# u from unsplit f32 products, S5 buffers moved, and output tables built in the weight rings

**Profile.** The page is one execution under the profiler, slowest core; times in us unless marked ns, Lnnn a source line. Parts: engine busy times, 40 slices in busy tenths (PEclk is TensorE's granted clock), DMA queues, the critical chain, the costliest instruction groups (busy, mean ns, idle before and its releaser), DMA issues.

```text
span 595.4 us, 9330 instructions; the slowest of 8 cores (583.2 to 595.4 us)
## 1 busy us (share of the span) xinstructions
PE 516.8 (87%) x3492; PEld 479.7 (81%) x3492; DVE 443.8 (75%) x802; ACT 256.9 (43%) x462; POOL 223.3 (38%) x190
## 2 busy tenths in 40 slices
PE   1999699896685889882998999998999999999993
PEld 0884279895674778771998999998999999999993
DVE  0889999996999898983125767664798888886563
ACT  4424820002242432111174656445686666657540
POOL 2000899900977570020015735001634444440111
PEclk9999889999699799996998899999999999999998
DMA  7995613489612135797347556442667677767731
GB/s 168 302 293 207 241 36 92 107 169 220 203 38 71 37 107 157 222 152 164 105 133 221 161 158 206 151 128 72 193 220 241 217 225 221 220 212 215 231 121 57
DMA packets 33884, 99.67 MB, mean 167 GB/s; under 512 B 4912, under 2 KB 11312, under 8 KB 33712
## 3 DMA queue, kind: packets, MB, share of 16 engines
q1 hardware_dynamic: 28048, 92.14, 49.9%
q10 hardware_dynamic: 4752, 3.79, 3.5%
q0 software_dynamic: 1040, 3.15, 2.9%
HBM read 93.40 MB, written 5.67 MB: 166 GB/s over the span
## 4 chain that ended last, share of the span: by engine, by line
PE 56%; DVE 21%; DMA 12%; issue 4%; ACT 4%; POOL 1%; ACTq 1%; SPq 0%; DVEq 0%; POOLq 0%
PE bank L491 18%; PE bank L494 9%; PE bank L527 6%; PE bank L481 5%; PE bank L483 5%; PE bank L482 5%; DMA M<-scratch_L 4%; DMA WR<-W_all 3%; PE bank L549 3%; DMA XS<-xT 2%; DMA scratch_U<-UB 2%; DVE WLO L1167 2%; PE bank L620 1%; DMA scratch_L<-LL 1%; PE bank L777 1%
## 5 line engine op out<-in xcount | busy, mean ns | idle before, releaser
L1167 DVE TENSOR_TENSOR WLO<-WR,WHI 128x1024 fp32r<-128x1024 f32 x102 | 129.1, 1270 | 10.4 <-ACT WHI L881 10.3
L881 ACT ACTIVATE WHI<-WR 128x1024 fp32r<-128x1024 f32 x102 | 106.6, 1051 | 29.1 <-DMA WR<-W_all 12.3
L527 PE MATMUL bank<-XF,WR 128*128 128x208 f32 (+1 forms) x512 | 100.6, 351 | 5.8 <-DVE TG L1453 4.8
L491 PE MATMUL bank<-HNP,WHI 128*128 128x416 f32 x352 | 104.3, 366 | 0.0
L527 PEld LDWEIGHTS bank<-XF,WR 128*128 128x128 f32 x512 | 93.3, 196 | 9.6 <-issue 9.2
L494 PE MATMUL bank<-HNP,WLO 128*128 128x208 f32 x352 | 84.1, 258 | 0.0
L494 PEld LDWEIGHTS bank<-HNP,WLO 128*128 128x128 f32 x352 | 67.0, 190 | 0.0
L452 POOL TENSOR_TENSOR SUMS<-SUMS,SQS 128x208 f32<-128x208 f32 x20 | 28.6, 1429 | 100.8 <-ACT SQS L967 100.8
L491 PEld LDWEIGHTS bank<-HNP,WHI 128*128 128x128 f32 x352 | 63.1, 188 | 0.3
L349 POOL TENSOR_TENSOR AC<-UP,RB 128x208 f32<-128x208 f32 x22 | 33.1, 1503 | 55.9 <-DVE UP L1517 55.9
L491 PE MATMUL bank<-ACTP,WHI 128*128 128x416 f32 x176 | 52.6, 367 | 0.0
(11 more groups left out here) (255 smaller groups left out, 1235.5 us busy)
## 6 DMA issues: line engine op xcount, KB each, us to landing
WR<-W_all SPq DMA_DIRECT2D x150, 512.0 KB, 4.4
XS<-xT SPq DMA_DIRECT2D x8, 513.0 KB, 6.5
scratch_U<-UB ACTq DMA_DIRECT2D x32, 115.0 KB, 5.5
U<-scratch_U SPq DMA_DIRECT2D x4, 920.0 KB, 9.2
M<-scratch_L POOLq DMA_DIRECT2D x8, 256.0 KB, 14.2
MEM<-memT SPq DMA_DIRECT2D x4, 256.0 KB, 5.6
scratch_L<-LL POOLq DMA_DIRECT2D x1, 1024.0 KB, 8.4
XR<-xT SPq DMA_DIRECT2D x1, 832.0 KB, 14.3
```

The lines of the kernel that those rows point to most:

```text
L491: return mm(out[:, 0:2 * OWN], w[0], x.rearrange("p h t -> p (h t)"), start=first, stop=last)
L527: last = mm(bank(r)[:, 0:width], WR[n % RAWS][:, c * P:(c + 1) * P], x(k), start=k == 0, stop=k == len(cols) - 1)
L881: return nc.scalar.activation(out, in_, ACT.Copy, scale=scale)
L1167: return V.tensor_tensor(out, full, part.bitcast(F32), ALU.subtract)
```

**Starting point.**

- time before, median of 3: 595.57 us (592.78 to 597.83)
- profiled execution, its own time: 597.33 us
- its span, slowest core: 595.4 us
- busy: TensorE, VectorE, ScalarE, GpSimd: 516.8, 443.8, 256.9, 223.3 us
- first and last start of an own-column product of u, then the first conv product: 80.84 us, and 130.72 us
- TensorE idle ahead of the column sums of x (L583), waiting for XACC: 5.5 us
- busy 93 to 134 us: TensorE, VectorE, GpSimd: 38.95, 40.09, 25.65 us
- busy 150 to 180 us: TensorE, VectorE, GpSimd: 22.85, 29.69, 25.55 us
- busy 180 to 218 us: TensorE, VectorE, GpSimd: 27.29, 34.81, 27.46 us
- TensorE idle in wait for M: 24.8 us

**Reference program.**

```python
proj = jnp.einsum("bld,de->ble", xn, w_in)
u_s5, x_c, gate_b, gate_c, g = jnp.split(proj, ...)
u = u_s5.astype(f32).reshape(bsz, L, S5_GROUPS, S5_GROUP)
y = (s5_direction(u, ..., reverse=False) + s5_direction(u, ..., reverse=True))
# s5_direction: bu = B_bar u;  h_t = A_bar h_(t-1) + bu;  y = Re(C h)
y = jax.nn.gelu(y.reshape(bsz, L, D_S5) + s5_d * u_s5)
s5_out = (y @ w_glu_a) * jax.nn.sigmoid(y @ w_glu_b)
merged = gates[..., :D_MODEL] * s5_out + gates[..., D_MODEL:] * conv_out
```

**Change tried.** The u slots join WHOLE, so ScalarE and VectorE no longer split them, and the 816 other columns of x are kept once in f32 (XO) in place of a rounded part and a rest (RH, RL). VT, SWAP and TERMS get places outside UB, so three waits for the stores of UB go. The rings WHI and WLO hold nothing before the GLU, so GpSimd may build the W tables that lie there without waiting for the u products; it builds eight tables ahead of its first fold (two before) and 14 in all (10 before), VectorE two (six before).

```diff
-EARLY_RING, RING = 3, 4
+RING = 4
-WHOLE = [... if s in ("keys", "values", "conv", "gate", "co")]
+WHOLE = [... if s in ("keys", "values", "u", "conv", "gate", "co")]
-W_POOL, W_VECTOR = (0, 1, 8, 9, 10, 11, 12, 13, 14, 15), range(2, 8)
+W_FIRST = 8
+W_POOL, W_VECTOR = (0, 1, 2, 3, 4, 5, 6, 7, 8, 9, 12, 13, 14, 15), (10, 11)
-    RH, RL = at("RH", 53.75, [KT, REST], F32R), at("RL", 79.25, [KT, REST], F32R)
+    XO = at("XO", 53.75, [KT, REST])
-    CUTW = at("CUTW", 155.75, [QUAD, NPOW, GP])
+    CUTW = at("CUTW", 215, [QUAD, NPOW, GP])
-    VT = [at(f"VT{n}", 142 + 2 * n, ...
-    SWAP = [at(f"SWAP{n}", 146 + 1.625 * n, ...
-    TERMS = [at(f"TERMS{n}", 149.25 + 3.25 * n, ...
+    VT = [at(f"VT{n}", 194 + 2 * n, ...
+    SWAP = [at(f"SWAP{n}", 202.5 + 1.625 * n, ...
+    TERMS = [at(f"TERMS{n}", kb, ...) for n, kb in enumerate((75.5, 206.5))]
 # SyncE, x_load
-                sp.wait_ge(S("x_lo"), k - 1)
+                sp.wait_ge(S("x_hi"), 2 * (k - 1))
                 sp.wait_ge(S("x_sq"), k - 1)
 # GpSimd
-            if b in range(2, 12):
-                pool.wait_ge(res, RES0["conv"])
-            if i == 0:
-                pool.wait_ge(S("u_stored1"), 32 * P // GP)
-        w_table(W_POOL[0])
-        w_table(W_POOL[1])
+        for b in W_POOL[0:W_FIRST]:
+            w_table(b)
         pool.wait_ge(S("fold_powers"), 1)
         for i in range(NQ):
             fold_turned(i)
-            if i % 2:
-                w_table(W_POOL[2 + i // 2])
+            if i % 2 and W_FIRST + i // 2 < len(W_POOL):
+                w_table(W_POOL[W_FIRST + i // 2])
 # TensorE, u slots
-            if m == 0:
-                pe.wait_ge(S("x_lo"), KT)
-                dense(n, r + 1 + i, ALL, lambda k: (RH[:, k, cols], RL[:, k, cols]), HALF)
+                whole(n, r + 1 + i, ALL, lambda k: XO[:, k, cols], HALF)
 # ScalarE
-            copy(RH[:, k], XS[k % 2][:, HALO:], gain).then_inc(S("x_hi"), 1)
+            copy(XO[:, k], XS[k % 2][:, HALO:], gain).then_inc(S("x_hi"), 1)
-                act.wait_ge(S("u_stored0"), 32 * P // GP)
+                act.wait_ge(S("v_made"), NQ // 2 + V_POOL)
+                act.wait_ge(S("v_bwd"), NQ // 2 - V_POOL)
 # VectorE
-            dve.wait_ge(S("x_hi"), 2 * k + 2)
-            stt(RL[:, k], XS[k % 2][:, HALO:], ..., RH[:, k].bitcast(F32), ALU.mult, ALU.subtract)
-            if i == 0:
-                dve.wait_ge(S("u_stored1"), 32 * P // GP)
```

More of the change, by code:

```diff
@@ L82 @@
 DOWN_TILES = [(t // FT, t % FT) for t in range(8 * 22)]
-WHOLE = [n for s, c, _ in STAGES for n in range(SLOT0[s], SLOT0[s] + c) if s in ("keys", "values", "conv", "gate", "co")]
+WHOLE = [n for s, c, _ in STAGES for n in range(SLOT0[s], SLOT0[s] + c)
+         if s in ("keys", "values", "u", "conv", "gate", "co")]
 SPLIT = [n for n in range(SLOTS) if n not in WHOLE]
@@ L110, in ring @@
 def ring(n):
[L112 to L115, removed]
+    i = NTH[n]
+    return i % RING, SPLIT[i - RING] if i >= RING else None
 def slot_end(n):
@@ L187, in build @@
     S1, S2 = at("S1", 105.5, [GD]), at("S2", 105.75, [GD])
-    VT = [at(f"VT{n}", 142 + 2 * n, [QUAD * P]) for n in range(2)]
-    SWAP = [at(f"SWAP{n}", 146 + 1.625 * n, [QUAD, SEGS, SEG]) for n in range(2)]
-    TERMS = [at(f"TERMS{n}", 149.25 + 3.25 * n, [QUAD, SEGS, 2, SEG]) for n in range(2)]
+    VT = [at(f"VT{n}", 194 + 2 * n, [QUAD * P]) for n in range(2)]
+    SWAP = [at(f"SWAP{n}", 202.5 + 1.625 * n, [QUAD, SEGS, SEG]) for n in range(2)]
+    TERMS = [at(f"TERMS{n}", kb, [QUAD, SEGS, 2, SEG]) for n, kb in enumerate((75.5, 206.5))]
     LL, SKIP = at("LL", 120.5, [LAGS + 1, IN_BAND, GP]), at("SKIP", 181, [IN_BAND, GP])
@@ L279, in weights @@
                 sp.wait_ge(wlo, NTH[last] + 1)
-            if last in WHOLE or 0 <= last - SLOT0["u"] < HT:
+            if last in WHOLE:
                 name, count = slot_end(last)
@@ L420, in _ @@
             v_table(q)
-        pool.wait_ge(S("x_lo"), KT)
+        pool.wait_ge(S("x_sq"), KT)
         pool.wait_ge(S("x_root"), 3)
@@ L1308, in x_tile @@
         def x_tile(k):
-            dve.wait_ge(S("x_hi"), 2 * k + 2)
-            stt(RL[:, k], XS[k % 2][:, HALO:], gains[:, 0, k:k + 1], RH[:, k].bitcast(F32), ALU.mult, ALU.subtract
-                ).then_inc(S("x_lo"), 1)
             if k:
```

**Predicted.** TensorE was taken to bound the u slots and VectorE the states stage behind them. Terms of 3 - 5 - 9 = -11 us gave 584.6 us, taken as 586 for possibly late GpSimd tables, range 578 to 594.

**Effect.** The kernel now needs 1.4% less time.

The changed kernel took 586.91 us, median of 4 executions (586.88 to 588.12). The kernel before took 596.7 us beside it, median of 4 (592.78 to 601.8). The ratio is 0.9855, with a 95% interval of 0.9808 to 0.9902. All ratios here go by executions in the fast state alone, so the one of 601.8 us is left out of it. The median of the other three is 595.57 us, so the gain is 8.7 us. The forecast was 586 us.

What follows compares the result with a forecast made beforehand.

Steps and rivals of the forecast that it cites:

- the sum of 584.6: Whole kernel: u slots +3, folds' wait -5, VectorE's tables -9, together -11 us, giving 584.6 us.
- late tables on GpSimd: Start of the folds: GpSimd may end its tables late and hold the first folds, so 586 in place of 584.6 us.
- 9 of the 15.6 us of four tables: States stage: VectorE builds four tables fewer, near 3.9 us each; 9 us counted, as TensorE, ScalarE and GpSimd then bound.
- the folds no longer wait for the stores: minus 5: Near the states stage's start: the stores of UB keep their 12.65 us, but the folds stop waiting, 5 us less.
- 3 - 5 = -2: First fold: u slots ending 3 us later, less 5 us of waiting for the stores.
- six more tables fit into GpSimd's idle time: GpSimd ahead of its folds: six additional early tables, about 25 us, fit its idle 29.7 us.
- end 3 us later: u slots, net: slower products less the returns from UB waits and earlier x, 3 us later.
- The x chain: Ahead of the u slots: x arrives sooner without RL, taking about 4 of TensorE's 5.5 us wait for XACC.
- 9 less 2: u slots: 64 plain f32 products cost 9 us more, while 2 us of waits for UB go.
- a shift of the stage carries to the end: From the scan on: the round trip through M follows the states stage, so a shift there carries to the end.
- its first term: u slots on TensorE: 0.70 us per plain f32 product against 0.56 for three f32r records, 9 us more, net 3 later.
- the rival of the prediction: Ticks or loads hold the states stage: 3 us return against 9 lost in u slots, 600 us; slower by over 1%: 0.06.

**Why the prediction was right, and where a step of it missed.**

The forecast was 586 us against 586.91 us measured, and on the chip of that measurement the size and the sign held. That the two numbers lie so near is in part luck. The terms of the forecast gave 11 us less at the end of the states stage, and 6.25 us less were measured there (at the first product of the lags, which follow it). Another 4.3 us came behind that point, which no term had counted, and the forecast had been raised from the sum of 584.6 to 586 for late tables on GpSimd, which did not come late. The main cause of the gain is the table split: four of VectorE's six W tables went to GpSimd, out of the eight ticks of the states stage that VectorE bounded. With that split undone and all else of the change kept, cores at full clock took 584.6 us against 580.1 (means on one chip, each with a spread of 4 to 5 us), and in the traces the stretch from the first fold to the lags took 75.2 us against 64.5, that from the last copy of u to the lags 87.6 against 82.3. In the trace of the first chip the tick of the fourth pair of folds shrank from 13.17 to 7.54 us, with VectorE now waiting for ScalarE. The prediction had counted 9 of the 15.6 us of four tables for it. The four ticks that lost a table lost 6.9 us, and from the first fold to the lags the two traces differ by 71.8 - 65.2 = 6.6 us. The mechanism was right and the term too large: 5.6 us of it lie in the fourth tick, the one of the four that also holds a long conv step on VectorE, and the other three together became only 1.3 us shorter. Nor are these 5.6 us all table. The conv step's last two instructions took 2.85 us beside a GpSimd table before and 0.91 us without one after, and TensorE no longer waits 6.04 us there, after which it had been granted 0.50, its level of 1.2 GHz.

The step that failed is "the folds no longer wait for the stores: minus 5". The first fold came 0.95 us earlier, at 148.85 us, where 3 - 5 = -2 was forecast, and it came even that much earlier only because the u slots ended sooner than forecast. The wait was gone, and another stood in its place: the chain of powers ER and EI, which the first fold also needs, took 16 us, from the last copy of u to its last step, where it had taken 11.1. GpSimd finished its seventh early table and built its eighth beside it, and small products of VectorE took up to 1.38 us in place of 0.22. The prediction checked that six more tables fit into GpSimd's idle time. It did not ask what VectorE did in that time; its caution named only late tables, and GpSimd was in fact done at 138.85 us, 9.7 us before it could fold. Two runs show it. With the three waits for the stores put back into the changed kernel, cores at full clock took 578.8 us, no longer than without them (579.8 and 580.1 on two other chips). With six early tables in place of eight, on the same chip as the run with the waits put back, the powers took 11.1 us, the lags came 76.8 us behind the last copy of u in place of 82.4, and cores at full clock took 574.7 us.

The Trainium skill, in SBUF — State Buffer, section Who interferes with whom, says that a VectorE instruction with two SBUF inputs contends with a GpSimd instruction that reads SBUF. The trace agrees: products and sums with both inputs in SBUF took 1.12 to 1.39 us when they met a table instruction of 1.22 to 1.41 us, and 0.21 to 0.28 us when they did not.

The u slots were forecast to end 3 us later and ended 0.85 us later. The x chain gave 4.35 us where 4 were counted. From the first product to the last copy they took 56.05 us where they had taken 50.6, so 5.4 us more, and the forecast was 9 less 2, which is 7. The product cost as forecast, 0.70 us of busy time. What was too large is the difference: the three f32r records that it replaced had cost 37.0 us for 64 products, 0.58 us each and not 0.56, so the term was 44.5 - 37.0 = 7.5 us and not 9, and less the 2 us of waiting it gives the 5.4 us. The Trainium skill, in FP8 and Floating Point Precision, section TensorE Precision Notes, says that true f32 takes four passes through the array; the trace agrees, as an estimate of four passes of 408 columns, with one column a cycle at 2.4 GHz, is 0.68 us, and the products took 0.70.

That a shift of the stage carries to the end was right, but the end moved by more: 6.25 us at the lags, 9.1 us at the first product with M, 10.55 us at the end. Of the rest, 2.1 us lie in the store of LL, which took 8.05 us before and 5.93 after (medians of the cores). On another chip the kernel before itself had 55.0 us from the lags to the product with M, as the changed kernel had on the first one (54.4), where it had taken 56.95. So that part is more likely the chip or the moment than the change; at full clock on the other chip the change was worth 586.8 - 580.1 = 6.7 us, near the 6.25 us at the lags. This was argued from the numbers and not tested.

What the prediction did not see at all is that its first term hangs on the granted clock. Where TensorE was granted 0.81 in the u slots, the changed kernel's u slots took 68.1 us and those of the kernel before 54.65 us. Cores with a mean clock of 0.90 to 0.94, nearly all of which had the 0.81 there, took 597.9 us changed and 592.4 us before, and on that chip the whole change came out at a ratio of 1.0108 (1.0008 to 1.0208). The u part by itself, without moved buffers or tables, cost 13.5 us on such cores and 2.9% of the time in the timed comparison. So the rival of the prediction, u slots that lose more than the rest returns, does happen, by a condition that it had not named.

The shares add up, at full clock on the chip where the changed kernel ran again, to: u part -3.3 us (not found in the two profiled cores, and +1.7 us on another chip), moved buffers +1.1 us (584.6 against 583.5, inside the spread), tables -4.5 us. At the lower clock they are +13.5, -4.0 and -4.0 us there. On the other chip, where the changed kernel ran only with the waits for the stores put back, they are +13.7, -1.1 and -8.2 us. So the cost of the u part at the lower clock was found twice, while the split of the rest between buffers and tables at that clock is not settled.

**What to carry to other kernels.**

When a wait is taken away, list everything else that the waiting instruction needs, and cost those with the neighbours that the same change puts beside them: filling GpSimd's idle time can lengthen VectorE's work in that time. A stage moved from several products with rounded operands to one plain f32 product should be costed at the clock that busy chips grant as well, since it then has no slack to lose. And where the slowest of eight cores sets the time, compare cores at the same granted clock before comparing kernels.

**What the runs showed of the hardware.**

A granted clock of 0.81 held flat through the u slots on many cores of two chips, in every kernel, the kernel before among them; it is neither of the two levels, 1.2 and 2.4 GHz. In one execution of the changed kernel, cores 0 and 1 had it from about 24 to 187 us and cores 4 and 5 from about 280 to 435 us. Cores 0 and 1 had a mean clock of 0.926 and 0.925 and cores 2 and 3 had 0.976 and 0.973, with spans of 601.0, 600.7, 573.3 and 577.3 us. In one execution of the kernel before, cores 2 and 3 had it from 20 to 180 us and cores 0 and 1 from 82 to 244 us. In every profiled execution that had it, it came by pairs of neighbouring cores.

The Trainium skill, in TensorE: Matmul & The Clock Gate, section Seeing it yourself, names a third state at 13/16 of the clock, which takes a whole die. The traces agree with the level, 0.81. They do not agree with the whole die: in the stretch from 95 to 110 us core 0 was granted 0.81 and core 3 of the same die 1.00, and the measurement decides here.

At that clock the plain f32 products of 408 columns followed it: busy time for 64 of them went from 44.5 to 54.3 us, by a factor of 1.22, where 1/0.81 is 1.23. The f32r records, three for each product, did not: their starts lie 187 ns apart at full clock and 209 ns at 0.81, and together they kept TensorE busy for 36.9 and 41.6 us, a factor of 1.13. The u slots made of them grew by a factor of 54.65/52.6 = 1.04 only, as at full clock TensorE had also waited 2.0 to 3.6 us for UB there.
